# MoE dispatch in a hybrid encoder: experts' rows gathered by an indirect DMA and transposed, in place of TensorE products with a 0/1 matrix

## The chip, the cores and the metric

The kernel runs on one NeuronCore of a Trainium2 chip. The metric is the device time of one execution in microseconds. The core has five engines that run side by side and meet through semaphores: TensorE (PE; its weight loads are shown apart as PEld), VectorE (DVE), ScalarE (ACT), GpSimd (POOL) and SyncE (SP, which here only issues DMAs).

## The reference

Two post-norm layers on an input of 256 tokens by 1024 features. Layer 0 is attention with a spatial gate and then a dense SwiGLU; layer 1 is a state-space mixer (S5) and then a mixture of experts. Only the last part is touched:

```python
def moe_swiglu(x, router_w, w_gate, w_up, w_down):
    t = x.reshape(-1, D)
    logits = jnp.dot(t, router_w)
    top_val, top_idx = lax.top_k(logits, TOP_K)          # top 2 of 8
    top_w = jax.nn.softmax(top_val, axis=-1)
    combine = jnp.einsum('tk,tke->te', top_w, jax.nn.one_hot(top_idx, N_EXPERTS))
    out = jnp.zeros_like(t)
    for e in range(N_EXPERTS):
        out = out + combine[:, e:e + 1] * swiglu(t, w_gate[e], w_up[e], w_down[e])
    return out.reshape(Bsz, S, D)
# swiglu(x) = (silu(x @ w_gate) * (x @ w_up)) @ w_down, hidden width 2816; x <- LayerNorm(alpha * x + out)
```

The output must agree with a float32 computation.

## The kernel before

**Turns.** The kernel does not run every expert on all tokens. Each expert gets one turn, in which up to 128 of its tokens (rows) go through its weights. Turns 1 to 8 are the eight experts; up to three more turns take what is over 128 rows for an expert, and they are skipped at run time where no expert has so many. On these data none is run.

**A turn.** The hidden width of 2816 is cut into 11 chunks of 256 columns, numbered 0 to 10. Each chunk has three weight tiles (items) of 128 x 2048 float32, 1 MB each: two for gate and up (the two halves of the contraction), one for down. SP loads them from DRAM into a ring of 11 slots (`mem`). To keep float32 accuracy at the speed of the fp32r format every operand is split into a high and a low part: ACT casts an item into `wh` (L615), DVE writes the rest `mem - wh` into `wl` (L637), and `products` on PE issues three matmuls for each tile of 128 x 512 (L564 to L566: high by low, low by high, high by high). `wh` and `wl` have one buffer for each of the three items of a chunk, so ACT's cast of an item waits until PE has used the same item of the chunk before (semaphores `gu_used`, `down_ok`).

**The order on PE inside a turn** (`swiglu_pe`): gate and up of chunk c, then down of chunk c-1, then two transposes of `h` of chunk c (L583, `turn_h`); chunks 2 to 10 are a loop (`pe.Fori`). Before the down of chunk c, ACT must have cast its item and the transposed `h` (`hTh`), and DVE must have written `wl` and `hTl`. In the turn's first chunk, after gate and up, the outputs of the turn before are added back to their tokens: `scatter`, eight matmuls of 128 x 512 (L967, L968).

**The end of a turn** (`before_last`, between the transposes of chunk 10 and the down of chunk 10, which has no gate and up before it): PE transposes the weighted choice matrix of this turn for the scatter (L978, two), takes each row's weight with two products of one column (L980), and then does the `gather` of the next turn (L954). `pg` is a matrix of 256 tokens by 128 rows that has a 1 where the token is the expert's row; DVE builds it from positions (`tokens_hot`, L1587, after chunk 6). For each of 8 slices of 128 features PE multiplies `x_tok` by `pg`, over two halves of the tokens: 16 float32 products of 128 x 128, which put the chosen rows, already transposed, into two PSUM banks (5 and 7). A float32 product is two passes on PE, so the trace shows 32. ACT copies the banks to `xh` (L1179), DVE writes the low part `xl` (L1446), and gate and up of the next turn multiply these.

**What sets the order around the change.** The instruction streams of the engines are written out by hand; each engine runs its own in order. There is no scheduler.

Of the kernel before, what the change touches and what calls it, by code (L numbers as in the profile page):

```python
# [9 lines left out]
P = 128  # L10
D = 1024
KT = D // P
SEQ = 256
MT = SEQ // P
# [11 lines left out]
NCH = FF // FC  # L26
NE = 8
# [4 lines left out]
PER = 3  # L32
# [6 lines left out]

NOV = 2 * SEQ // (P + 1)  # L40
TURNS = 1 + NE + NOV
ALPHA = (2.0 * 2) ** 0.25
EPS = 1e-5
NEG = -1e30
# [44 lines left out]
def build(nc, a, out):  # L89
    with ExitStack() as ctx:  # L90
# [4 lines left out]
        def sbuf(name, shape, dt=F32):  # L95
            return ctx.enter_context(nc.sbuf_tensor(name, [P] + list(shape), dt))
# [41 lines left out]
        over_i = sbuf("over_i", [2 + NOV], I32)  # L138
        top_i = sbuf("top_i", [MT, 8], U32)
        iota8, iotaP = sbuf("iota8", [NE]), sbuf("iotaP", [P])  # L140
        tri, ones = sbuf("tri", [P]), sbuf("ones", [P])
        pw_i = sbuf("pw_i", [NT], I32)

# [2 lines left out]
        pgc = xTf[:, 2 * P:4 * P].rearrange("z (m n) -> z m n", m=MT)  # L146
        scat = nc.alloc_sbuf_tensor_at("scat", [P, MT, P], F32R, offset=xT_base + 16 * P)

        y_hi = nc.alloc_sbuf_tensor_at("y_hi", [P, 2, D // 2], F32R, offset=xT_base + 24 * P)
        y_lo = sbuf("y_lo", [4, D // 2], F32R)  # L150
        yl = y_lo[:].rearrange("z a b -> z (a b)").rearrange("z (k n) -> z k n", k=KT)
# [95 lines left out]
        def dram(name, shape):  # L247
            return nc.dram_tensor(name, shape, F32, kind="Internal").ap()

        q_d = dram("q_d", (KT, L * 2 * PR, 2, P))  # L250
        w1_d = dram("w1_d", (KT, P, 16 * P))
        w2_d = dram("w2_d", (KT, P, 2 * 2 * PR * (L + 1) * CG))
        t_d = dram("t_d", (KT, P, 8 * P))
# [12 lines left out]
            hot_ok gath_ps xe_hi xe_lo scat_ps scat_sb y_hi_ok y_lo_ok put_ps acc_ok sel_ok rank_ps route_ok   # L266
            u_ps u_sb wk_in0 wk_in1 wk_in2 wk_in3 wk_in4 wk_in5 wk_in6 wk_in7 t_in t_used
            s_sb fix_ok sr_ok y_ps y_g yt_ps yt_sb
            rt_ps gap_ok gap_exp w_ok over_ok pos_ok out_sent wk_used""".split()
        s = {n: sem(n) for n in names}  # L270
        slot_full = [sem(f"slot_full{i}") for i in range(R)]
# [35 lines left out]
        def _(sp):  # L307
# [5 lines left out]
                sp.dma_start(w_in_v[:, :, cols], a["w_in"].rearrange("z (k n) -> z k n", k=KT)[:, :, cols]  # L313
                             ).then_inc(s[f"win_in{n}"], 16)
            sp.dma_start(wr_sb[:].rearrange("z k e -> z (k e)"), a["w_router"]).then_inc(s["eye_in"], 16)
            for dst, n in ((iota8, "iota8"), (iotaP, "iotaP"), (tri, "tri")):
                sp.dma_start(dst[:], a[n]).then_inc(s["eye_in"], 16)
            sp.dma_start(pick[:].rearrange("z a b n -> z (a b n)"), a["pick"]).then_inc(s["eye_in"], 16)
            for dst, n in ((sguT.rearrange("z a b -> z (a b)"), "sguT"), (sgub, "sgub"),
# [133 lines left out]
        def _(pool):  # L453
# [69 lines left out]
            ln_params(2)  # L523
            ln_params(3)

            for m in range(MT):
                pool.tensor_scalar(res[:, m], x_tok[:, m], ALPHA, None, ALU.mult).then_inc(s["acc_ok"], 2)
            pool.wait_ge(s["rt_ps"], MT)
# [25 lines left out]
                    pstep(pool.tensor_tensor(mt, src, hot.unsqueeze(1).to_broadcast([P, MT, NE]), ALU.mult))  # L554
                    total(dst[:, :, 1 + NE + i:2 + NE + i], mt)
            pstep(pool.tensor_scalar(posx[:, :, 1 + NE:TURNS], posx[:, :, 1 + NE:TURNS], -float(P), None, ALU.add))
            pool.tensor_copy(over_i[:], nf[:, 0:2 + NOV]).then_inc(s["over_ok"], 1)

# [32 lines left out]
                                  (wh[:, 2, w], wl[:, 2, w]), start and t == 0, stop and t == SUB - 1)  # L593
            mm.then_inc(s["down_ok"], 1)

        def swiglu_pe(pe, turn, after_first, before_last):
            n = turn * NCH
            gate_up(pe, n)
            after_first()
            turn_h(pe, n)  # L600
            gate_up(pe, n + 1)
            down(pe, n, True, False)
            turn_h(pe, n + 1)
            with pe.Fori(2, NCH) as c:
                gate_up(pe, c + n)
                down(pe, c + (n - 1), False, False)
                turn_h(pe, c + n)
            before_last()
            down(pe, n + (NCH - 1), False, True)

# [6 lines left out]
        def swiglu_act(act, turn, uses):  # L617


            n = turn * NCH  # L620
            for c in range(NCH):
                for part in range(PER):

                    cc = c + (1 if part < 2 else 0)
                    i = cc * PER + part
                    split_hi(act, n + cc, part, (MOE_ITEM0 + i) % R, uses(i))
                    if part == 0:
                        act.wait_ge(s["gu_used"], 2 * (n + c) + 2)
                        act.wait_ge(s["h_ok"], n + c)
                        act.activation(sg[:, 0, :], ps[:, 4, 0:FC], ACT.Silu).then_inc(s["silu_ok"], 1)  # L630
                    elif part == 2:
                        act.wait_ge(s["tr_ps"], n + (c + 1))
                        act.copy(hTh[:].rearrange("z t n -> z (t n)"), ps[:, 6, 0:FC]).then_inc(s["hT_hi"], 1)

        def split_lo(dve, n, j, slot):
            dve.wait_ge(s["gu_hi" if j < 2 else "dn_hi"], 2 * n + (j + 1) if j < 2 else n + 1)
# [32 lines left out]
        def _(pe):  # L669
# [167 lines left out]
            def group_tokens():  # L837

                pe.wait_ge(s["xT_sb"], 12)
                pe.wait_ge(s["eye_in"], 80)  # L840
                for gg in range(2):
                    for jj in range(2):
                        for q in range(4):
                            for jq in range(4):
                                o = 32 * q
                                mm = pe.matmul(ps[32 * jq:32 * jq + 32, q, gg * SEQ:(gg + 1) * SEQ],
                                               pick[o:o + 32, gg, jj, :], x2T[o:o + 32, :, 2 * jq + jj, :],
                                               start=jj == 0, stop=jj == 1)
                mm.then_inc(s["u_ps"], 1)
# [85 lines left out]
            pe.sem_inc(s["gu_used"], 2 * NCH)  # L935
            for n in ("tr_ps", "down_ok"):
                pe.sem_inc(s[n], NCH)
            pe.wait_ge(s["eye_in"], 64)
            turn_x(None, 4, logits)

            pe.wait_ge(s["sel_ok"], 1)
# [3 lines left out]
            pe.matmul(ps[:, 7, 2 * NE:3 * NE], ones[:], sel[:, 0], start=True, stop=False)  # L945
            pe.matmul(ps[:, 7, 2 * NE:3 * NE], ones[:], sel[:, 1], start=False, stop=True).then_inc(s["rank_ps"], 1)

            def gather(turn):

                pe.wait_ge(s["hot_ok"], turn)  # L950
                for b, k0 in ((5, 0), (7, KT // 2)):
                    for k in range(k0, k0 + KT // 2):
                        for m in range(MT):
                            mm = pe.matmul(ps[:, b, (k - k0) * P:(k - k0 + 1) * P], x_tok[:, m, k * P:(k + 1) * P],  # L954
                                           pg[:, m, :], start=m == 0, stop=m == MT - 1)
                    mm.then_inc(s["gath_ps"], 1)
# [14 lines left out]
            def expert_pe(turn):  # L971
                pe.wait_ge(s["xe_lo"], 2 * turn)

                def before_last():
                    pe.wait_ge(s["acc_ok"], 4 * turn + 4)

                    for m in range(MT):
                        pe.transpose(ps[:, 2, m * P:(m + 1) * P], pgc[:, m, :], ident[:])  # L978
                    for m in range(MT):
                        mm = pe.matmul(ps[:, 2, MT * P:MT * P + 1], pgc[:, m, :], combx[:, m, bass.ds(turn, 1)],  # L980
                                       start=m == 0, stop=m == MT - 1)
                    mm.then_inc(s["scat_ps"], 1)
                    gather(turn + 1)

                swiglu_pe(pe, turn, lambda: scatter(turn), before_last)

            pe.wait_ge(s["route_ok"], 1)
            gather(1)
            with pe.Fori(1, 1 + NE) as turn:
                expert_pe(turn)  # L990
            pe.wait_ge(s["over_ok"], 1)
# [696 lines left out]
def layouts(inp):  # L1688
# [50 lines left out]
    o["pick"] = c(np.tile(pick.reshape(32, -1), (4, 1)))  # L1739
    o["eye16"] = c(np.tile(np.eye(CG, dtype=np.float32), (8, 1)))  # L1740
    o["iota8"] = c(np.tile(np.arange(NE, dtype=np.float32), (P, 1)))
    o["iotaP"] = c(np.tile(np.arange(P, dtype=np.float32), (P, 1)))
    o["tri"] = np.triu(np.ones((P, P), np.float32), 1)
    pos = np.arange(SEQ, dtype=np.float32)
# [19 lines left out]
```

## Time and profile before

| | us |
|---|---|
| median of 3 runs | 1411.13 (1408.43 to 1412.29) |
| profiled execution, its own time | 1409.12 |
| its span, first to last instruction | 1407.2 |
| PE busy | 1241.5 (88%) |
| DVE busy | 1108.5 (79%) |
| ACT busy | 757.1 (54%) |
| POOL busy | 109.6 (8%) |
| DMA, whole span | 406.64 MB, mean 289 GB/s |

How to read it: the rows further down come from one profiled execution, with times in us from the start of the span. The eight experts' turns fill the span from about 584 us to 1387 us; before that stand layer 0 and the S5 part, after it the last layer norm and the store. "PEclk" is the clock that TensorE was granted, where 1.00 is 2.4 GHz and 0.50 is 1.2 GHz. A piece in square brackets, as in [0.25 <-DVE hTl L652], is the idle time of that engine just before the instruction and the instruction that ended it. Durations of matmuls overlap: the rate at which PE goes on is the distance from start to start.

### The profile page before, as it was taken

Reading aid. Unit: us, or ns where it says so; the run is one execution under the profiler, and the core shown is the slowest. Engines: PE = TensorE matmul, PEld = TensorE weight load, DVE = VectorE, ACT = ScalarE, POOL = GpSimd, SP = SyncE. Lnnn points to the kernel's source line nnn. Section 1 sums busy time; section 2 is a strip of 40 time slices with the busy share of each in tenths; the row PEclk is TensorE's granted clock in tenths of the full one; section 3 lists DMA queues with packets and bytes.
Section 4 is the critical chain, followed back from the end, with each engine's and each line's share of the span. In section 5 each row is a group of like instructions: output and inputs, shape, how many; then the busy total and the mean of one; then the engine's idle time right before and its main releaser. Section 6 shows DMA issues by size and latency. Waiting matters only on the chain.

```text
span 1407.2 us, 18719 instructions
## 1 busy us (share of the span) xinstructions
PE 1241.5 (88%) x6818; PEld 994.2 (71%) x6818; DVE 1108.5 (79%) x1138; ACT 757.1 (54%) x739; POOL 109.6 (8%) x125
## 2 busy tenths in 40 slices
PE   6938699989566596899999999999999999999994
PEld 3533577778455475788888888888888888888883
DVE  8375889987544537499799899898897997997996
ACT  1241333343111444377677677676776776776772
POOL 0313710000000001640000000000000000000000
PEclk9979899999765588799999999999999999999997
DMA  8445689998697454299799799799799797897960
GB/s 319 134 181 90 223 295 332 284 331 281 202 384 303 184 209 165 71 377 366 304 378 363 299 376 369 297 368 371 306 373 369 294 377 313 358 363 301 379 239 31
DMA packets 73501, 406.64 MB, mean 289 GB/s; under 512 B 8816, under 2 KB 23920, under 8 KB 27888
## 3 DMA queue, kind: packets, MB, share of 16 engines
q1 hardware_dynamic: 67824, 376.69, 69.2%
q0 software_dynamic: 5632, 29.37, 7.3%
q8 instruction: 27, 0.44, 0.1%
q14 instruction: 18, 0.15, 0.0%
HBM read 382.43 MB, written 23.59 MB: 289 GB/s over the span
## 4 chain that ended last, share of the span: by engine, by line
PE 68%; DVE 16%; issue 5%; DMA 5%; ACT 5%; SPq 1%; DVEq 0%; ACTq 0%
PE ps L564 19%; PE ps L566 19%; PE ps L565 19%; DVE mem L1210 6%; PE ps L706 3%; DVE ffn_wl L1439 2%; DMA mem<-in_ffn_w 2%; ACT wh L615 2%; PE ps L861 2%; PE ps L583 1%; DVE res L1217 1%; DMA mem<-in_s_bt 1%; PE ps L768 1%; DVE sg L1210 1%; DMA mem<-in_w_in 1%
## 5 line engine op out<-in xcount | busy, mean ns | idle before, releaser
L637 DVE TENSOR_TENSOR wl<-mem,wh 128x2048 fp32r<-128x2048 f32 x266 | 609.4, 2294 | 73.4 <-ACT wh L615 72.4
L615 ACT CAST wh<-mem 128x2048 fp32r<-128x2048 f32 x266 | 507.7, 1912 | 127.4 <-PE ps L566 127.3
L564 PE MATMUL ps<-wh,xl 128*128 128x512 f32 x704 | 281.4, 400 | 2.9 <-DVE xl L1446 1.6
L566 PE MATMUL ps<-wh,xh 128*128 128x512 f32 x704 | 274.9, 390 | 0.0
L565 PE MATMUL ps<-wl,xh 128*128 128x512 f32 x704 | 274.2, 390 | 0.0
L564 PEld LDWEIGHTS ps<-wh,xl 128*128 128x128 f32 x704 | 132.1, 188 | 29.8 <-issue 4.7
L566 PEld LDWEIGHTS ps<-wh,xh 128*128 128x128 f32 x704 | 132.1, 188 | 28.6
L565 PEld LDWEIGHTS ps<-wl,xh 128*128 128x128 f32 x704 | 132.4, 188 | 25.3
L564 PE MATMUL ps<-wh,hTl 128*128 128x512 f32 x352 | 137.9, 392 | 2.0 <-DVE hTl L652 2.0
L566 PE MATMUL ps<-wh,hTh 128*128 128x512 f32 x352 | 137.3, 390 | 0.0
L565 PE MATMUL ps<-wl,hTh 128*128 128x512 f32 x352 | 137.0, 389 | 0.0
L1090 ACT CAST ffn_wh<-mem 128x2048 fp32r<-128x2048 f32 x33 | 62.9, 1909 | 66.1 <-DMA mem<-in_ffn_w 34.3
L1439 DVE TENSOR_TENSOR ffn_wl<-mem,ffn_wh 128x2048 fp32r<-128x2048 f32 x33 | 79.5, 2414 | 23.3 <-ACT ffn_wh L1090 22.1
L1210 DVE TENSOR_TENSOR mem<-mem 128x1024 f32<-128x1024 f32 (+7 forms) x81 | 72.6, 896 | 10.9 <-DMA mem<-in_s_bt 5.0
L564 PEld LDWEIGHTS ps<-wh,hTl 128*128 128x128 f32 x352 | 66.0, 188 | 17.0 <-DVE hTl L652 3.5
L566 PEld LDWEIGHTS ps<-wh,hTh 128*128 128x128 f32 x352 | 66.1, 188 | 13.8
L565 PEld LDWEIGHTS ps<-wl,hTh 128*128 128x128 f32 x352 | 66.1, 188 | 13.5
L564 PE MATMUL ps<-ffn_wh,ffn_xl 128*128 128x512 f32 x176 | 72.9, 414 | 1.4 <-DVE ffn_xl L1446 1.4
L630 ACT ACTIVATE sg<-ps 128x256 f32<-128x256 f32 x88 | 33.9, 385 | 70.7 <-PE ps L566 70.7
L565 PE MATMUL ps<-ffn_wl,ffn_xh 128*128 128x512 f32 x176 | 70.6, 401 | 0.0
L566 PE MATMUL ps<-ffn_wh,ffn_xh 128*128 128x512 f32 x176 | 70.4, 400 | 0.0
L1210 DVE TENSOR_TENSOR mem<-ps,mem 128x1152 f32<-128x1152 f32 (+1 forms) x48 | 46.1, 960 | 5.7 <-DMA t_d<-mem 4.4
(237 smaller groups left out, 1524.3 us busy)
## 6 DMA issues: line engine op xcount, KB each, us to landing
mem<-in_moe_w SPq DMA_DIRECT2D x266, 1024.0 KB, 6.7
mem<-in_ffn_w SPq DMA_DIRECT2D x33, 1024.0 KB, 8.8
w_d<-mem SPq DMA_DIRECT2D x8, 1152.0 KB, 8.4
mem<-w_d SPq DMA_DIRECT2D x8, 1152.0 KB, 6.2
mem<-q_d POOLq DMA_DIRECT2D x8, 1024.0 KB, 17.5
mem<-in_s_bt POOLq DMA_DIRECT2D x8, 1024.0 KB, 10.9
w_d<-mem POOLq DMA_DIRECT2D x8, 1024.0 KB, 9.7
mem<-w_d SPq DMA_DIRECT2D x8, 1024.0 KB, 8.3
```

Source lines behind the costliest of these rows:

```text
L564: pe.matmul(o, ll, rh, start=start, stop=False)
L565: pe.matmul(o, lh, rl, start=False, stop=False)
L566: return pe.matmul(o, lh, rh, start=False, stop=stop)
L583: mm = pe.transpose(ps[:, 6, t * P:(t + 1) * P], h[:, 0, t * P:(t + 1) * P], ident[:])
L615: act.copy(wh[:, j, :], ring[:, slot, :]).then_inc(s["gu_hi" if j < 2 else "dn_hi"], 1)
L630: act.activation(sg[:, 0, :], ps[:, 4, 0:FC], ACT.Silu).then_inc(s["silu_ok"], 1)
L637: dve.tensor_tensor(wl[:, j, :], ring[:, slot, :], wh[:, j, :].bitcast(F32), ALU.subtract).then_inc(s["gu_lo" if j < 2 else "dn_lo"], 1)
L706: mm = pe.matmul(bank(4 * m + n, PROJ_N), xT[:, k, m * P:(m + 1) * P], w_in_v[:, k, n * PROJ_N:(n + 1) * PROJ_N], start=k == 0, stop=k == ...
L861: mm = pe.matmul(ps[64 * g2:64 * g2 + 64, 6 + k % 2, ((d * 2 + ri) * PR + p) * NC:((d * 2 + ri) * PR + p + 1) * NC], w1_at(k)[:, w + 64 * ...
L1090: act.copy(ffn_wh[:, j, :], ring[:, j, :]).then_inc(s["ffn_gu_hi" if j < 2 else "ffn_dn_hi"], 1)
L1210: step(dve.tensor_tensor(o, x, y, op))
L1439: dve.tensor_tensor(ffn_wl[:, j, :], ring[:, j, :], ffn_wh[:, j, :].bitcast(F32), SUB_).then_inc(s["ffn_gu_lo" if j < 2 else "ffn_dn_lo"], 1)
```

## The change

Tokens are written to DRAM once, before the turns (`xs_d`, 1 MB, one DMA of POOL). In each turn, after the transposes of chunk 7, PE multiplies `pg` by the token numbers `tok_i` (two products of one column, four passes), which gives for each of the next turn's 128 rows the number of its token; ACT copies the numbers to `got_i` as integers; POOL issues an indirect DMA that fetches these 128 rows of 4 KB from `xs_d` into `got` (512 KB); and at the turn's end, where the 16 products stood, PE waits for the DMA and transposes the eight slices of `got`. To make a place for the new products after chunk 7, the loop over chunks 2 to 10 is cut in two, 2 to 7 and 8 to 10. The first turn's rows are still gathered by the products (`gather_first`).

```diff
+MID = 8
...
+        got = mem[:, R * ITEM + 2 * PER * ITEM + 2 * KT * P:][:, 0:D]
+        got_i = sbuf("got_i", [1], U32)
...
+        xs_d = dram("xs_d", (SEQ, D))
...
-            for dst, n in ((iota8, "iota8"), (iotaP, "iotaP"), (tri, "tri")):
+            for dst, n in ((iota8, "iota8"), (iotaP, "iotaP"), (tri, "tri"), (tok_i, "tok_i")):
                 sp.dma_start(dst[:], a[n]).then_inc(s["eye_in"], 16)
...
+            pool.dma_start(xs_d.rearrange("(m p) d -> p m d", p=P), x_tok[:]).then_inc(s["xs_out"], 16)
             for m in range(MT):
                 pool.tensor_scalar(res[:, m], x_tok[:, m], ALPHA, None, ALU.mult).then_inc(s["acc_ok"], 2)
...
-            pool.tensor_copy(over_i[:], nf[:, 0:2 + NOV]).then_inc(s["over_ok"], 1)
+            pstep(pool.tensor_copy(over_i[:], nf[:, 0:2 + NOV]))
+            pool.sem_inc(s["over_ok"], 1)
+
+            def fetch(turn):
+
+                pool.wait_ge(s["got_ok"], turn)
+                pool.indirect_dma_start(got, None, xs_d, bass.IndirectOffsetOnAxis(got_i[:], 0)
+                                        ).then_inc(s["got_in"], 16)
+
+            pool.wait_ge(s["xs_out"], 16)
+            for turn in range(1, 1 + NE):
+                fetch(turn)
...
-            with pe.Fori(2, NCH) as c:
-                gate_up(pe, c + n)
-                down(pe, c + (n - 1), False, False)
-                turn_h(pe, c + n)
+            for lo, hi in ((2, MID), (MID, NCH)):
+                with pe.Fori(lo, hi) as c:
+                    gate_up(pe, c + n)
+                    down(pe, c + (n - 1), False, False)
+                    turn_h(pe, c + n)
+                if hi == MID:
+                    at_mid()
             before_last()
             down(pe, n + (NCH - 1), False, True)
...
                         act.copy(hTh[:].rearrange("z t n -> z (t n)"), ps[:, 6, 0:FC]).then_inc(s["hT_hi"], 1)
+                        if c == MID - 1:
+                            act.wait_ge(s["idx_ps"], turn)
+                            act.wait_ge(s["got_in"], turn * 16 - 16)
+                            act.copy(got_i[:], ps[:, 3, 0:1]).then_inc(s["got_ok"], 1)
...
-                    gather(turn + 1)
-
-                swiglu_pe(pe, turn, lambda: scatter(turn), before_last)
+                    pe.wait_ge(s["got_in"], turn * 16)
+                    for b, k0 in ((5, 0), (7, KT // 2)):
+                        for k in range(k0, k0 + KT // 2):
+                            mm = pe.transpose(ps[:, b, (k - k0) * P:(k - k0 + 1) * P], got[:, k * P:(k + 1) * P], ident[:])
+                        mm.then_inc(s["gath_ps"], 1)
+
+                def at_mid():
+                    pe.wait_ge(s["acc_ok"], 4 * turn + 4)
+                    pe.wait_ge(s["hot_ok"], turn + 1)
+                    for m in range(MT):
+                        mm = pe.matmul(ps[:, 3, 0:1], pg[:, m, :], tok_i[:, m:m + 1], start=m == 0, stop=m == MT - 1)
+                    mm.then_inc(s["idx_ps"], 1)
+
+                swiglu_pe(pe, turn, lambda: scatter(turn), at_mid, before_last)
 
             pe.wait_ge(s["route_ok"], 1)
-            gather(1)
+            gather_first()
```

The instructions on PE from the transposes of chunk 10 to the down of chunk 10, in the kernel before. `combx` are the rows' weights, `xT` the memory in which `pg` lies, `ps` is PSUM, `mem` the large buffer that holds the ring and, in the changed kernel, `got`.

```order
L583 MATMUL ps<-ident,h 128x128 [waits h_ok]
L583 MATMUL ps<-ident,h 128x128
L604 REGISTER_ALU
L604 COMPARE_AND_BRANCH
L975 ISA
L978 MATMUL ps<-ident,xT 128x128 [waits acc_ok]
L978 MATMUL ps<-ident,xT 128x128
L980 REGISTER_ALU
L980 MATMUL ps<-combx,xT 128x1
L980 ISA
L980 MATMUL ps<-combx,xT 128x1
L950 REGISTER_ALU
L954 MATMUL ps<-xT,x_tok 128x128 [waits hot_ok]
L954 MATMUL ps<-xT,x_tok 128x128 x15
```

The same place on PE in the changed kernel, from the loop's end on (its line numbers are its own):

```order
L627 COMPARE_AND_BRANCH
L1007 MATMUL ps<-ident,xT 128x128 [waits acc_ok]
L1007 MATMUL ps<-ident,xT 128x128
L1009 REGISTER_ALU
L1009 MATMUL ps<-combx,xT 128x1
L1009 ISA
L1009 MATMUL ps<-combx,xT 128x1
L1012 REGISTER_ALU
L1015 MATMUL ps<-ident,mem 128x128 [waits got_in]
L1015 MATMUL ps<-ident,mem 128x128 x7
```

Sixteen products have given way to eight transposes that wait for the DMA; what stands ahead of them has stayed.

The new seam on PE in the changed kernel, between the transposes of chunk 7 and gate and up of chunk 8 (L592 to L609 belong to `gate_up` and `down`):

```order
L605 MATMUL ps<-ident,h 128x128 [waits h_ok]
L605 MATMUL ps<-ident,h 128x128
L627 REGISTER_ALU
L627 COMPARE_AND_BRANCH
L1019 ISA
L1020 REGISTER_ALU [waits acc_ok]
L1022 MATMUL ps<-tok_i,xT 128x1 [waits hot_ok]
L1022 MATMUL ps<-tok_i,xT 128x1
L627 UNCONDITIONAL_BRANCH
L627 ISA
```

In the kernel before, only the two transposes and the loop's own branch stand at this place.

## Rows read from the trace of the kernel before

**Rows 1.** The page: span, and the granted clock in 40 equal slices (tenths).
```profile
span 1407.2 us, 18719 instructions
PEclk9979899999765588799999999999999999999997
```
**Rows 2.** Windows of one turn each (columns named by the first line).
```profile
core 0: us, PE busy (x) PEld busy (x) DVE busy (x) ACT busy (x) POOL busy (x), PEclk, DMA share, GB/s
682.00:782.10 100.10, 99.63 (x466) 82.02 (x465) 88.26 (x67) 71.67 (x60) 0.00 (x0) 1.00 0.87 346
...
1282.40:1382.40 100.00, 99.48 (x466) 81.88 (x465) 88.09 (x67) 71.62 (x60) 0.00 (x0) 1.00 0.66 262
```
**Rows 3.** Timeline of PE at turn 3's end: start, duration, instruction, idle before.
```profile
876.50 0.38 PE L583 MATMUL ps<-ident,h 128*128 128x128 f32 x2
876.72 0.38 PE L978 MATMUL ps<-ident,xT 128*128 128x128 f32 x2
876.93 0.50 PE L980 MATMUL ps<-combx,xT 128*128 x4
877.30 3.82 PE L954 MATMUL ps<-xT,x_tok 128*128 128x128 f32 x32
881.37 0.50 PE L564 MATMUL ps<-wh,hTl 128*128 128x512 f32 x1 [0.25 <-DVE hTl L652]
```
**Rows 4.** Timeline of DVE at the same place.
```profile
876.20 2.29 DVE L637 TENSOR_TENSOR wl<-mem,wh 128x2048 fp32r<-128x2048 f32 x1 [0.37 <-ACT wh L615]
878.68 2.29 DVE L637 TENSOR_TENSOR wl<-mem,wh 128x2048 fp32r<-128x2048 f32 x1 [0.19 <-ACT wh L615]
880.89 0.42 DVE L652 TENSOR_TENSOR hTl<-ps,hTh 128x256 fp32r<-128x256 f32 x1
```
**Rows 5.** Timeline of ACT: chunk 7's end, and turn 3's end.
```profile
852.85 0.37 ACT L633 CAST hTh<-ps 128x256 fp32r<-128x256 f32 x1
...
876.75 1.90 ACT L615 CAST wh<-mem 128x2048 fp32r<-128x2048 f32 x1 [0.59 <-PE ps L566]
...
881.15 0.59 ACT L1179 CAST xh<-ps 128x512 fp32r<-128x512 f32 x1 [1.20 <-PE ps L954]
```
**Rows 6.** Timeline of PE's weight loads between chunks 7 and 8.
```profile
850.81 0.20 PEld L583 LDWEIGHTS ps<-ident,h 128*128 128x128 f32 x2 [0.29 <-DVE h L649]
851.36 0.19 PEld L564 LDWEIGHTS ps<-wh,xl 128*128 128x128 f32 x1 [0.35 <-issue]
```
**Rows 7.** Windows around pauses of PE in other stages (columns as in rows 2).
```profile
186.00:189.00 3.00, 3.00 (x15) 2.35 (x13) 2.96 (x3) 1.16 (x1) 0.00 (x0) 1.00 0.52 218
189.40:191.40 2.00, 0.14 (x1) 0.14 (x2) 1.78 (x5) 0.41 (x2) 0.33 (x1) 1.00 0.87 270
191.80:194.80 3.00, 3.00 (x9) 2.42 (x8) 2.85 (x3) 2.44 (x3) 0.00 (x0) 0.50 1.03 337
195.00:198.00 3.00, 3.00 (x15) 2.48 (x14) 3.00 (x3) 0.06 (x1) 0.00 (x0) 1.00 0.98 260
...
547.80:549.80 2.00, 0.00 (x0) 0.00 (x0) 1.77 (x4) 1.32 (x2) 0.00 (x0) 1.00 0.42 94
550.00:552.00 2.00, 0.00 (x0) 0.00 (x0) 1.83 (x6) 1.64 (x2) 0.00 (x0) 0.50 0.91 385
...
1385.00:1387.50 2.50, 0.00 (x0) 0.00 (x0) 1.28 (x1) 0.97 (x1) 0.00 (x0) 1.00 0.01 3
1387.70:1389.60 1.90, 1.90 (x8) 1.32 (x8) 0.00 (x0) 1.28 (x1) 0.00 (x0) 1.00 0.02 4
...
92.10:95.80 3.70, 3.70 (x18) 3.26 (x19) 3.11 (x5) 1.95 (x5) 0.00 (x0) 0.50 0.01 2
96.00:97.70 1.70, 1.52 (x11) 0.91 (x9) 1.41 (x3) 1.42 (x3) 0.00 (x0) 1.00 0.00 0
...
383.90:389.40 5.50, 5.50 (x13) 4.29 (x14) 0.15 (x1) 0.00 (x0) 0.00 (x0) 0.50 0.70 250
```
**Rows 8.** DMA issues of POOL: count, KB each, us to landing.
```profile
mem<-q_d POOLq DMA_DIRECT2D x8, 1024.0 KB, 17.5
...
lnp<-in_ln_b POOLq DMA_DIRECT2D x4, 512.0 KB, 9.3
```
**Rows 9.** Timeline ahead of the turns: POOL's wait.
```profile
570.02 0.31 POOL L529 MEMSET scat<- 128x256 f32 x1 [2.67 <-PE ps L930]
```

More of the change, by code:

```diff
@@ L140, in build @@
         iota8, iotaP = sbuf("iota8", [NE]), sbuf("iotaP", [P])
+        tok_i = sbuf("tok_i", [MT])
         tri, ones = sbuf("tri", [P]), sbuf("ones", [P])
@@ L268, in build @@
             s_sb fix_ok sr_ok y_ps y_g yt_ps yt_sb
+            idx_ps got_ok got_in xs_out
             rt_ps gap_ok gap_exp w_ok over_ok pos_ok out_sent wk_used""".split()
@@ L556, in _ @@
             pstep(pool.tensor_scalar(posx[:, :, 1 + NE:TURNS], posx[:, :, 1 + NE:TURNS], -float(P), None, ALU.add))
-            pool.tensor_copy(over_i[:], nf[:, 0:2 + NOV]).then_inc(s["over_ok"], 1)
+            pstep(pool.tensor_copy(over_i[:], nf[:, 0:2 + NOV]))
[7 more added lines that the diff above has]
+                fetch(turn)
+            n_over = pool.value_load(over_i[0:1, 0:1], min_val=0, max_val=NOV)
+            for i in range(NOV):
+                with pool.If(n_over > i):
+                    fetch(i + (1 + NE))
         def products(pe, o, lhs, rhs, start, stop):
@@ L594, in down, with swiglu_pe @@
             mm.then_inc(s["down_ok"], 1)
-        def swiglu_pe(pe, turn, after_first, before_last):
+        def swiglu_pe(pe, turn, after_first, at_mid, before_last):
             n = turn * NCH
@@ L839, in group_tokens @@
                 pe.wait_ge(s["xT_sb"], 12)
-                pe.wait_ge(s["eye_in"], 80)
+                pe.wait_ge(s["eye_in"], 96)
                 for gg in range(2):
@@ L937, in _ @@
                 pe.sem_inc(s[n], NCH)
-            pe.wait_ge(s["eye_in"], 64)
+            pe.wait_ge(s["eye_in"], 96)
             turn_x(None, 4, logits)
@@ L946, in _, with gather_first @@
             pe.matmul(ps[:, 7, 2 * NE:3 * NE], ones[:], sel[:, 1], start=False, stop=True).then_inc(s["rank_ps"], 1)
-            def gather(turn):
-                pe.wait_ge(s["hot_ok"], turn)
+            def gather_first():
+                pe.wait_ge(s["hot_ok"], 1)
                 for b, k0 in ((5, 0), (7, KT // 2)):
@@ L1741, in layouts @@
     o["iota8"] = c(np.tile(np.arange(NE, dtype=np.float32), (P, 1)))
+    o["tok_i"] = c(np.arange(SEQ, dtype=np.float32).reshape(MT, P).T)
     o["iotaP"] = c(np.tile(np.arange(P, dtype=np.float32), (P, 1)))
```

## The prediction, made before the changed kernel had run

> **What bounds the kernel now.** I read the page first, then windows of one turn each, then the timelines of PE, DVE and ACT around a turn's end and around the seam after chunk 7, and last the granted clock around every pause of PE. The span is 1407.2 us [rows 1]. From 682 us on the seven windows of a turn each read alike (the first and the last stand in [rows 2]): 100.0 to 100.1 us, PE busy 99.5 to 99.6 of them, clock 1.00, DVE 88, ACT 72, the DMA engines 0.87. So PE sets the pace, and the reader might expect that every product taken from PE shortens a turn. The place decides whether that is so. At the turn's end the gather starts at 877.30 and its 32 passes take 3.82 us, until 881.12; the down of chunk 10 then waits 0.25 us more, for hTl of DVE, and starts at 881.37 [rows 3]. DVE had no pause that the gather made: it wrote wl of one item from 876.20, of the next from 878.68 and hTl from 880.89 to 881.31 [rows 4]. Its second item waited for ACT's cast, which began at 876.75, released by PE's down of chunk 9, work that lies ahead of the gather [rows 5]. The 4.9 us from 876.50 to 881.37 are the time in which the last item is split, and the gather lies in their shadow. What waits for the gather itself is ACT's second copy of xh, 1.20 us, at 881.15 [rows 5]; its product, xl, is wanted only after the down of chunk 10.
>
> **The products removed, the transposes added.** The time taken from PE is 3.82 us a turn. Two transposes take 0.21 us from start to start (876.72 to 876.93 [rows 3]), so eight take 0.84: PE would be done at 877.30 + 0.84 = 878.14, with the drain 878.3, and would then stand idle until 881.37, for 3.1 us. The start of the down is hTl's and does not move. Gain: 0.00. Its bound, if the releaser had been the gather after all, is 3.82 - 0.84 = 3.0 us a turn, and on the other side nothing.
>
> **The new seam after chunk 7.** Four passes of one column each are added on PE. The same four for the weights take 876.93 to 877.30 = 0.37 us [rows 3]. They lie on the path, since PE is full there. In the kernel before, PE waits at just this seam for h (0.29 us) and then stands 0.35 us more, with nothing to wait for, before the first load of chunk 8 [rows 6]: that is the loop's branch, which shows because the queue had run empty. In the change a branch that ends the loop, four passes, and a branch into a second loop stand there. If the second branch is hidden under the four passes and the first costs what it does now, the price is 0.4 us; if the passes hide in the 0.35 us, nothing; if both branches show, 0.37 + 0.35 = 0.7 us. I take 0.4, eight times: 3.2 us (0 to 5.8). The wait for pg is none, as DVE builds it after chunk 6. ACT's copy of one column (with its wait) stands after hTh, 852.85 + 0.37 [rows 5]; ACT is idle 28 us of a turn [rows 2] and next waits for PE, so it costs nothing; were ACT late by it, the next cast would be late by some 0.2 us.
>
> **The indirect DMA.** ACT's copy ends near 853.5; PE wants the rows at 877.30, so 24 us are there. The trace has no indirect DMA. Nearest rows: POOL's 512 KB land in 9.3 us, its 1 MB with repeated rows in 17.5 us [rows 8]. I take 10 us, hidden; both ends are below 24. It adds 0.5 MB to the 33 MB of a turn, which moves the DMA share from 0.87 to 0.88; nothing on PE waits for weights there. POOL does nothing else in a turn [rows 2], so nobody stands behind its waits.
>
> **The edits ahead of the turns.** POOL issues the 1 MB store before it scales the tokens; it waited 2.67 us for PE afterwards [rows 9], which hides an issue. The semaphore for the overflow is now sent one step later, and the first to need it, DVE after chunk 6, is far off. SP loads one more small constant behind the input weights, which PE needs only for the router. All nothing; uncovered, they would cost half a microsecond each, once.
>
> **The clock.** This is the term that decides. A turn's end now has 3.1 us in which PE does nothing, after 1.8 us of thin work (twelve transposes, four passes of one column). Now PE is never idle there and the clock is 1.00 in every turn [rows 2]. Pauses elsewhere show what the clock does. PE ran full to 189, had next to nothing (0.14 us busy) from 189.4 to 191.4, and from 191.8 to 194.8 the clock was at 0.50 (1.2 GHz), although PE worked there without a break; from 195.0 it was 1.00 again [rows 7]. With no work from 547.8 on, the clock was still 1.00 in the window to 549.8 and 0.50 in the next one. A pause that covers 1385.0 to 1387.5, with full work before and after, left it at 1.00 [rows 7]. I went through the whole trace in steps of half a microsecond: of 12 pauses of 2 us or more that began at full clock, 11 ended, or were followed within a microsecond, at half clock; of those of 1.7 us or less between dense work none did. So the new pause is of the kind that mostly, not always, drops the clock. I take 7 of 8 turns.
>
> The price of a drop: at half clock 9 matmuls fit where 15 do at full [rows 7], start to start 0.427 against 0.228 us, so that each microsecond of low clock under work loses 0.47 us. After the resumption the low clock lasted some 3.2 us in the case at 191.8 and some 5.5 us in the one at 383.9, where the pause before was longer [rows 7]. That is 1.5 to 2.6 us a drop; I take 1.7, nearer to the shorter, since the pause at 189.4 is the likest. Seven drops: 11.9 us. All of it is on the path: behind it PE is full up to the next seam, with no idle time that could take it up.
>
> **Sum.** 0 + 3.2 + 11.9 = 15.1 us on the profiled execution's 1409.12 (span 1407.2, 1.9 around it): 1424.2. The median of the runs shown is 2.0 above that execution, so I forecast 1426, slower by 1.1%.
>
> A rule of the Trainium skill bears on the 1.8 us of thin work. First the row: from 92.1 to 95.8 us PE ran nothing but transposes of 128 x 128 at half clock, and in the window from 96.0 on, still after transposes alone, the clock was 1.00 [rows 7]. So here transposes did bring the clock up. The page TensorE: Matmul & The Clock Gate, Part 4 (PE-mode transpose), has it that work in transpose mode does not count as PE being busy. By that rule every turn's end would be 4.9 us without work that counts, and all turns would drop; the row speaks against it.
>
> **The rivals.**
> - *The clock holds.* The transposes and products ahead and the down behind are enough, as at 1384.8 [rows 7]. Then only the seam is left: 1409.1 + 3.2 = 1412.3, on the scale of the median 1414.3, 0.23% up, which a measurement of this kernel does not tell from no change (it can tell about 0.3%). For it: that one pause, of the same kind and length. Against: the pause at 189.4, which was shorter and did drop the clock. It decides once fewer than one turn in eight drops. Chance 0.13.
> - *The gather was on the path.* Then each turn gains 3.0 - 0.4 = 2.6 us, eight turns 20.8, and the time is 1388 (1390 on the median's scale). It needs a turn's end in which the down follows the gather at once; the 0.25 us of wait for hTl in every turn speak against it. Chance 0.05.
> - *Every turn drops, and for longer.* If transposes do not hold the clock, eight drops at the long price of 2.1 to 2.6 us make 17 to 21 us, with the seam 20 to 24: 1431 to 1435 on the median's scale. The Trainium skill's rule above would have this outcome. Against it is the row at 92.1. Chance 0.12.
> - *The rows come late.* If the indirect DMA took 35 us, twice the slowest row of POOL, PE would wait 11 us a turn, 88 in all: 1514. For it: no row shows such a DMA. Chance 0.03.
>
> **How the numbers follow.** My forecast has the rest, 0.67, and by itself reaches from five drops of 1.5 us and a free seam (1409.1 + 7.5 = 1416.6, so 1418.6) to eight of 2.1 and a seam of 5.8 (1431.7, so 1433). The range that should hold 8 in 10 takes in the rival in which the clock holds: 1413 to 1433. Slower by over 0.3% has the forecast, the long drops, the late rows, in all 0.82, less 0.03 for mild cases: 0.79. Within 0.3%: 0.14. Faster: 0.07.
>
> **What would show it.** In the profile after: PE's down of chunk 10 released by hTl, with an idle time before it of about 3 us, not 0.25; the same 4.9 us from the transposes of h to it; windows from there to the scatter with a clock between 0.50 and 1.00 in most turns; turns of 101.5 to 102.5 us; the matmuls of the new seam 0.4 us; no wait of PE for the DMA. I am wrong if the clock reads 1.00 throughout the turns, if a turn is shorter than 100 us, or if PE's transposes are released by the DMA.

## The result, and the profile after

The changed kernel takes 1424.47 us in the median of 4 runs (1421.12 to 1427.92), the kernel before, on the same chip, 1410.06 us (4 runs, 1408.43 to 1412.29). The ratio is 1.0097, with a 95% interval from 1.0071 to 1.0123: slower by 1.0%. The profiled executions are 1421.12 us and 1409.12 us, 12.0 us apart.

From the page of the kernel after, to be laid beside [rows 1]: the span, busy times, granted clock by slice, and from its fifth and sixth parts the down matmul that follows the pause, and the new DMA.

```profile
span 1419.3 us, 18449 instructions
PE 1234.1 (87%) x6658; PEld 981.5 (69%) x6658; DVE 1110.2 (78%) x1138; ACT 755.1 (53%) x747; POOL 129.0 (9%) x134
PEclk9978899999755587899999999999999999999997
L586 PE MATMUL ps<-wh,hTl 128*128 128x512 f32 x352 | 141.0, 400 | 24.0 <-DVE hTl L681 24.0
L570 POOL DMA_INDIRECT mem<-xs_d,got_i x8 | 19.9, 2493 | 732.3 <-ACT got_i L662 732.3
```

PE has less to do and the kernel is longer. The 24.0 us ahead of the down matmul are eight waits of 3.0 us, each for hTl of DVE, where [rows 3] had 0.25. The slices of granted clock do not help here: in the 22 that lie after 650 us both pages read 9 almost throughout, since a dip of 3.4 us disappears in a slice of 35. Short windows are needed. Turns of the kernel after (from one copy of w_slot by ACT to the next; the columns are those of [rows 2]):

```profile
core 0: us, PE busy (x) PEld busy (x) DVE busy (x) ACT busy (x) POOL busy (x), PEclk, DMA share, GB/s
678.68:780.69 102.01, 98.92 (x444) 80.80 (x444) 88.23 (x67) 71.48 (x63) 2.57 (x1) 0.98 0.87 345
780.69:882.71 102.02, 98.94 (x444) 80.84 (x444) 88.22 (x67) 71.51 (x62) 2.54 (x1) 0.98 0.87 344
882.71:983.17 100.46, 97.38 (x444) 79.63 (x444) 88.23 (x67) 71.51 (x62) 2.55 (x1) 1.00 0.88 350
983.17:1085.15 101.98, 98.90 (x444) 80.79 (x444) 88.22 (x67) 71.50 (x62) 2.54 (x1) 0.98 0.86 344
...
781.00:782.90 1.90, 0.00 (x0) 0.00 (x0) 1.90 (x3) 0.83 (x2) 0.00 (x0) 1.00 1.02 431
783.00:784.40 1.40, 1.40 (x6) 1.18 (x7) 1.11 (x2) 0.00 (x0) 0.00 (x0) 1.00 0.72 181
784.50:787.85 3.35, 3.35 (x10) 2.61 (x9) 0.00 (x0) 0.63 (x1) 0.00 (x0) 0.50 0.97 401
788.00:789.40 1.40, 1.40 (x8) 1.15 (x7) 0.96 (x1) 0.33 (x1) 0.00 (x0) 1.00 1.04 439
...
883.00:884.90 1.90, 0.00 (x0) 0.00 (x0) 1.90 (x3) 0.86 (x2) 0.00 (x0) 1.00 1.02 431
885.10:889.50 4.40, 4.40 (x20) 3.59 (x21) 1.23 (x3) 1.12 (x1) 0.00 (x0) 1.00 0.86 330
...
1393.70:1396.70 3.00, 3.00 (x12) 2.17 (x12) 1.14 (x2) 0.00 (x0) 0.00 (x0) 1.00 0.02 5
```

There are seven such turns, and each begins with the pause of one turn's end; the eighth pause lies behind the last of them. Six take 101.98 to 102.12 us, in the mean 102.05, at a mean clock of 0.98; the third takes 100.46 us at 1.00. In the kernel before, the seven take 99.97 to 100.12, in the mean 100.08. The lower windows show where the difference lies. The pause around 782 is followed by 1.4 us at full clock, then by some 3.4 us at 0.50 (1.2 GHz), of which the third row holds 3.35 with 10 matmuls, and from 788 on by full clock again; the pause around 884, of the same length and with the same neighbours, is followed by full clock and 20 matmuls in 4.4 us. So one drop costs 102.05 - 100.46 = 1.59 us, and what every turn has costs 100.46 - 100.08 = 0.38 us. Six drops and seven seams are 9.5 + 2.7 = 12.2 us; the seven turns together grew from 700.54 to 712.74 us, by 12.2. The eighth turn's down also runs at full clock (the last row), so of eight pauses six dropped the clock. The stretches ahead of the first turn shown and behind the last changed by 0.3 us or less. That is the whole loss.

The turn's end that answers to [rows 3], and the seam that answers to [rows 6] (start, duration, instruction, idle before):

```profile
880.12 0.38 PE L605 MATMUL ps<-ident,h 128*128 128x128 f32 x2
880.34 0.38 PE L1007 MATMUL ps<-ident,xT 128*128 128x128 f32 x2
880.56 0.50 PE L1009 MATMUL ps<-combx,xT 128*128 x4
880.92 1.07 PE L1015 MATMUL ps<-ident,mem 128*128 128x128 f32 x8
885.00 0.50 PE L586 MATMUL ps<-wh,hTl 128*128 128x512 f32 x1 [3.00 <-DVE hTl L681]
...
854.12 0.20 PEld L605 LDWEIGHTS ps<-ident,h 128*128 128x128 f32 x2 [0.30 <-DVE h L678]
854.54 0.52 PEld L1022 LDWEIGHTS ps<-tok_i,xT 128*128 128x128 f32 x4 [0.23 <-issue]
854.98 0.19 PEld L586 LDWEIGHTS ps<-wh,xl 128*128 128x128 f32 x1
```

From the transposes of h to the down there are 4.88 us, as there were 4.87 in [rows 3]: the eight transposes have no wait ahead of them, and what they save has become pause. At the seam 0.23 us that wait for nothing in the trace stand ahead of the four passes, where [rows 6] had 0.35 ahead of chunk 8's first load, and nothing stands behind the passes. If these are the loops' branches, as the prediction reads them, the first shows and the second does not.

### The profile page after: what moved, and what is told of

Read it like the earlier page. It is cut to its first block, busy times and chain, and to the rows that moved or that the text cites. A ratio compares the mean times of both kernels' runs of the same rounds, so it can differ in the third digit from the quotient of the medians.

```text
span 1419.3 us, 18449 instructions
## 1 busy us (share of the span) xinstructions
PE 1234.1 (87%) x6658; PEld 981.5 (69%) x6658; DVE 1110.2 (78%) x1138; ACT 755.1 (53%) x747; POOL 129.0 (9%) x134
## 4 chain that ended last, share of the span: by engine, by line
PE 67%; DVE 17%; issue 5%; DMA 5%; ACT 5%; SPq 1%; DVEq 0%; ACTq 0%
PE ps L586 18%; PE ps L588 18%; PE ps L587 18%; DVE mem L1250 6%; PE ps L735 3%; DVE ffn_wl L1479 3%; ACT wh L640 2%; DMA mem<-in_ffn_w 2%; PE ps L890 2%; PE ps L605 1%; DVE res L1257 1%; PE ps L797 1%; SPq L387 1%; DMA mem<-in_s_bt 1%; DVE sg L1250 1%
## 5 line engine op out<-in xcount | busy, mean ns | idle before, releaser
L586 PE MATMUL ps<-wh,hTl 128*128 128x512 f32 x352 | 141.0, 400 | 24.0 <-DVE hTl L681 24.0
L588 PE MATMUL ps<-wh,hTh 128*128 128x512 f32 x352 | 141.0, 400 | 0.0
L587 PE MATMUL ps<-wl,hTh 128*128 128x512 f32 x352 | 140.5, 399 | 0.0
L570 POOL DMA_INDIRECT mem<-xs_d,got_i x8 | 19.9, 2493 | 732.3 <-ACT got_i L662 732.3
```

The source lines that it names most:

```text
L570: pool.indirect_dma_start(got, None, xs_d, bass.IndirectOffsetOnAxis(got_i[:], 0)).then_inc(s["got_in"], 16)
L586: pe.matmul(o, ll, rh, start=start, stop=False)
L587: pe.matmul(o, lh, rl, start=False, stop=False)
L588: return pe.matmul(o, lh, rh, start=False, stop=stop)
```

## The experiments

**Is it the pause that costs?** The theory has two parts, the clock (a pause that PE did not have) and the seam. Two kernels put products of 128 x 128 back into the pause, with no use for their result; all else is as in the changed kernel. fill12 has 12 of them (below), fill6 has 6. Every ratio below is to the kernel before, run beside the other on the same chip (medians 1409.77 to 1410.93 us). A rival would have it that the indirect DMA, or the missing products themselves, change the turn in some other way.

```diff
+                    for k in range(12):
+                        pe.matmul(ps[:, 3, 0:P], x_tok[:, 0, (k % KT) * P:(k % KT + 1) * P], pg[:, 0, :], start=True, stop=True)
```

> The changed kernel with twelve float32 products of 128x128 added on PE behind the eight transposes at each turn's end, into an unused PSUM bank and used by nothing. 24 passes at 3.82/32 = 0.12 us are 2.9 us, so PE's pause before the down of chunk 10 shrinks from 3.0 us to about 0.1 us; the DMA, the seam after chunk 7 and the extra ACT copy all stay. Theory 'clock': PE's clock reads 1.00 in every turn, and what is left over the kernel before is the seam, 8 x 0.4 = 3 us: 1412 to 1415 us. Rival 'DMA' (the indirect DMA, its descriptors and the 1 MB store slow the turns): the clock may mend, but the time stays near 1424. Rival 'seam' (loop split and index products cost about 1.5 us a turn): also 1424 or, as PE has more to do, above.

> As fill12 but with six products (12 passes, 1.4 us): PE's pause before the down of chunk 10 is about 1.6 us. Theory 'clock': pauses of 1.7 us or less did not drop the clock elsewhere in the trace, so the clock reads 1.00 in all or nearly all turn ends (none or at most two drop) and the time is 1412 to 1416. Rivals 'DMA' and 'seam': 1424.

Measured: fill12 1415.05 us (10 runs), 1.0033 times before, [1.0017, 1.0049]; fill6 1416.73 us (10 runs), 1.0038, [1.0024, 1.0051]. The down behind the filled pause, at fill12's third turn's end:

```profile
881.81 2.84 PE L1018 MATMUL ps<-xT,x_tok 128*128 128x128 f32 x24
884.97 0.50 PE L586 MATMUL ps<-wh,hTl 128*128 128x512 f32 x1 [0.31 <-DVE hTl L681]
```

and in fill6, with one whole turn:

```profile
784.07 0.50 PE L586 MATMUL ps<-wh,hTl 128*128 128x512 f32 x1 [1.65 <-DVE hTl L681]
...
681.33:781.79 100.46, 98.68 (x458) 81.03 (x457) 88.20 (x67) 71.49 (x62) 2.56 (x1) 1.00 0.90 353
```

The clock reads 1.00 in all seven turns of both, and these take 100.4 to 100.6 us, which is the one turn without a drop above. With more work on PE, the seven turns are together 9.6 us (fill12) and 9.8 us (fill6) shorter than in the changed kernel. fill6 still pauses for 1.65 us each turn and never drops. Its median is 5.8 us above before, where eight seams make 3.2 us, and 0.7 above the 1416 us that were expected at most. The excess is not in the turns, and I did not settle it. The stretch ahead of the first turn shown differs from kernel to kernel (it ends at 676.5 us in seam_only, at 678.7 in the changed kernel, at 682.1 in fill_transposes), so from here on the length of a turn is the sharper measure.

**How the pause's length matters.** fill3 has 3 of the products, and so a pause between those of fill6 and of the change.

> The changed kernel with three products (six passes, 0.7 us) behind the transposes at each turn's end: PE's pause before the down of chunk 10 is about 2.3 us, between the 3.0 us that dropped the clock in six of eight turn ends and the 1.65 us that never did. Theory 'the longer the pause, the more turn ends drop': one to four of the eight drop, each 1.6 us, so turns of either 100.4 or 102.0 us in the trace and 1414 to 1420 us in all. Rival 'a fixed limit between 2.3 and 3.0 us': none drops, 1413 to 1416. Rival 'a fixed limit below 2.3 us': all eight drop, 1425.

```profile
884.02 0.83 PE L1018 MATMUL ps<-xT,x_tok 128*128 128x128 f32 x6
887.18 0.50 PE L586 MATMUL ps<-wh,hTl 128*128 128x512 f32 x1 [2.33 <-DVE hTl L681]
...
782.83:884.90 102.07, 99.65 (x450) 81.51 (x450) 88.20 (x67) 71.47 (x62) 2.55 (x1) 0.98 0.87 344
884.90:985.29 100.39, 97.95 (x450) 80.39 (x450) 88.20 (x67) 71.51 (x63) 2.54 (x1) 1.00 0.88 350
```

Measured: 1423.65 us (4 runs), 1.0107, [1.0078, 1.0136], and six of the seven turns drop, at 102.04 to 102.07 us; the third, at 100.39, does not. That missed my expectation of one to four drops: shortening the pause from 3.00 to 2.33 us gave back nothing. So the theory that a longer pause drops more turns did not hold between these two lengths, and neither did a fixed limit, by which all or none would have dropped. In this program at this place, pauses of 0.3 and 1.65 us hold the clock in 7 turns of 7, those of 2.33 and 3.00 us in 1 of 7; in both kernels the eighth turn's down runs at full clock too.

**Do transposes hold the clock?** The same pause filled with 25 transposes by the identity.

```diff
+                    for k in range(25):
+                        pe.transpose(ps[:, 3, 0:P], x_tok[:, 0, (k % KT) * P:(k % KT + 1) * P], ident[:])
```

> The changed kernel with 25 transposes of 128x128 (3.0 us at 0.12) instead of products behind the eight transposes at each turn's end, into an unused bank. PE is busy to the down of chunk 10, but for nearly 5 us with transposes alone. Theory of the prediction (transposes hold the clock as products do): clock 1.00, turns of 100.4 us, 1412 to 1416 us. Rival, the rule of the Trainium skill, page TensorE: Matmul & The Clock Gate, Part 4, that work in transpose mode does not count as PE being busy: the clock drops in all eight turn ends, and for at least 1.6 us of loss each: turns of 102.0 us or more, 1424 us or above.

```profile
882.15 2.89 PE L1018 MATMUL ps<-ident,x_tok 128*128 128x128 f32 x25
885.31 0.53 PE L586 MATMUL ps<-wh,hTl 128*128 128x512 f32 x1 [0.26 <-DVE hTl L681]
...
682.10:782.49 100.39, 100.01 (x472) 82.36 (x471) 88.19 (x67) 71.48 (x62) 2.57 (x1) 1.00 0.89 350
```

Measured: 1415.65 us (7 runs), 1.004, [1.0017, 1.0062]. The clock is 1.00 in all seven turns, of 100.39 to 100.54 us: with the eight of the rows, some 3.7 us of nothing but transposes kept the clock as the products did. By the rule of the Trainium skill that the prediction weighed (TensorE: Matmul & The Clock Gate, Part 4: PE-mode transpose), fill_transposes should have dropped as the change does; the trace does not agree.

**The parts, one at a time.** dma_products is the changed kernel with DMA and seam, its rows fetched but not used, and the experts' rows made by the old products. seam_only is the kernel before with the split loop and the four passes, without DMA. transposes_only is the kernel before with the gather replaced by eight transposes of the first 128 tokens: no DMA and no seam; its experts from the second on work on those tokens' rows rather than on their own.

```diff
 dma_products, PE, against the changed kernel
-                    pe.wait_ge(s["got_in"], turn * 16)
...
-                            mm = pe.transpose(ps[:, b, (k - k0) * P:(k - k0 + 1) * P], got[:, k * P:(k + 1) * P], ident[:])
+                            for m in range(MT):
+                                mm = pe.matmul(ps[:, b, (k - k0) * P:(k - k0 + 1) * P], x_tok[:, m, k * P:(k + 1) * P],
+                                               pg[:, m, :], start=m == 0, stop=m == MT - 1)
 seam_only, PE, against the kernel before
-            with pe.Fori(2, NCH) as c:
+            for lo, hi in ((2, 8), (8, NCH)):
+                with pe.Fori(lo, hi) as c:
...
+                if hi == 8:
+                    at_mid()
 transposes_only, PE, against the kernel before
-                    gather(turn + 1)
...
+                            mm = pe.transpose(ps[:, b, (k - k0) * P:(k - k0 + 1) * P], x_tok[:, 0, k * P:(k + 1) * P], ident[:])
```

> The changed kernel, but the rows for the next turn are made by the sixteen products as before and the fetched rows are not used: store, seam, index copy and indirect DMA all run, and the turn's end has no pause. Theory 'clock': clock 1.00 in every turn, 1412 to 1415 us, the seam alone above the kernel before. Rival 'DMA': 1424, since the whole DMA work is there. Rival 'seam': 1424.

> The kernel before with the loop over chunks 2 to 10 split after chunk 7 and the two products of one column (four passes) put there, their result unused; no DMA, no copy, the gather by products as before. Theory 'clock' has 0.3 to 0.5 us a turn for this, 2.5 to 4 us in all: 1413, a ratio of 1.002 to 1.003, and turns of 100.4 to 100.5 us in the trace. Rival 'seam' has 1.5 us a turn: 1422. If the passes hide in the 0.35 us that the loop's branch takes there now: 1410 and turns of 100.05.

> The kernel before, but from turn 2 on the gather of sixteen products is replaced by eight transposes of the first 128 tokens, which need no DMA, no token numbers and no split loop; so the experts work on other rows than they should (the part of the computation that is changed). Theory 'clock': the pause of 3 us and the dropped clock are there in five to eight of the eight turn ends; 8 to 13 us over the kernel before, 1419 to 1423. Rivals 'DMA' and 'seam': neither is in this kernel, so its time is that of the kernel before, 1410, or below.

One turn of dma_products, then one of seam_only, then three of transposes_only, with its down at the ends of two turns and two windows of its longest:

```profile
681.95:782.32 100.37, 100.02 (x471) 82.44 (x470) 88.20 (x67) 71.68 (x63) 2.57 (x1) 1.00 0.88 350
```

```profile
676.51:776.97 100.46, 100.11 (x471) 82.44 (x470) 88.22 (x67) 71.61 (x61) 0.00 (x0) 1.00 0.87 345
```

```profile
681.29:781.32 100.03, 96.76 (x440) 79.21 (x440) 88.21 (x67) 71.43 (x61) 0.00 (x0) 1.00 0.88 346
781.32:882.97 101.65, 98.40 (x440) 80.35 (x440) 88.20 (x67) 71.45 (x61) 0.00 (x0) 0.98 0.86 341
...
984.67:1087.43 102.76, 99.49 (x440) 81.10 (x440) 88.20 (x67) 71.46 (x61) 0.00 (x0) 0.97 0.85 337
...
783.60 0.50 PE L564 MATMUL ps<-wh,hTl 128*128 128x512 f32 x1 [2.99 <-DVE hTl L652]
986.96 0.79 PE L564 MATMUL ps<-wh,hTl 128*128 128x512 f32 x1 [3.00 <-DVE hTl L652]
...
985.70:986.90 1.20, 0.00 (x0) 0.00 (x0) 1.20 (x3) 0.12 (x1) 0.00 (x0) 0.50 1.01 430
987.00:992.40 5.40, 5.40 (x13) 4.23 (x14) 1.09 (x2) 0.00 (x0) 0.00 (x0) 0.50 0.92 352
```

| kernel | median us (runs) | ratio to before, 95% | turns, us | turns with a drop |
|---|---|---|---|---|
| dma_products | 1415.24 (10) | 1.0026 [1.0011, 1.0041] | 100.37 to 100.44 | 0 of 7 |
| seam_only | 1414.00 (12) | 1.0029 [1.0013, 1.0045] | 100.45 to 100.50 | 0 of 7 |
| transposes_only | 1422.21 (4) | 1.0080 [1.0053, 1.0108] | 100.03 to 102.76 | 5 of 7 |

Three readings. The seam alone makes the turn 0.4 us longer, eight times 3.2 us, beside 3.4 between the medians. The indirect DMA costs the turns nothing: with it (dma_products) a turn is no longer than without it (seam_only), at a DMA share of 0.88 against 0.87. And transposes_only settles what the products themselves are worth at their old place: its two turns without a drop take 100.03 and 100.17 us, where the kernel before, with some 3 us more work on PE in each, takes 100.08. Taking them away gains nothing, and the pause that they leave, 3.0 us as in the changed kernel, drops the clock in five of seven turns, four times for 1.6 us and once for 2.7. That one time the low clock began within the pause, before 985.7, and lasted some 6.8 us, twice as long as in the others.

**Can the saving be had?** The pause exists because everything PE could do at the turn's end waits for the split of the last chunk's items. In reordered, PE's order is written anew: gate and up of the next expert's chunk 0 stand ahead of the down of chunk 10, the transposes of the rows stand ahead of the down of chunk 9, and the scatter of the expert before moves behind gate and up of chunk 1. ACT and DVE split the next rows during chunk 10, and scale the outputs during the next turn's chunk 0. reordered_products has the same order and makes the rows by the old products, with neither DMA nor seam. The core of it, on PE, against the changed kernel (left out, where the dots stand, are the waits and lines that keep their place, the seam, the eight transposes of `got`, and the transposes of `pgc` with the rows' weights):

```diff
             def expert_pe(turn):
...
+                n = turn * NCH
+                turn_h(pe, n)
+                gate_up(pe, n + 1)
+                scatter(turn)
+                down(pe, n, True, False)
...
+                gate_up(pe, n + (NCH - 1))
+                pe.wait_ge(s["got_in"], turn * 16)
...
+                down(pe, n + (NCH - 2), False, False)
+                turn_h(pe, n + (NCH - 1))
...
+                pe.wait_ge(s["xe_lo"], 2 * turn + 2)
+                gate_up(pe, n + NCH)
+                down(pe, n + (NCH - 1), False, True)
 
             pe.wait_ge(s["route_ok"], 1)
             gather_first()
+            pe.wait_ge(s["xe_lo"], 2)
+            gate_up(pe, NCH)
             with pe.Fori(1, 1 + NE) as turn:
                 expert_pe(turn)
```

> The changed kernel with another order at the turn's end: the fetched rows are transposed right behind gate and up of chunk 10, ACT and DVE make xh and xl there, and gate and up of the next turn's chunk 0 run between the transposes of h of chunk 10 and the down of chunk 10, as between any two chunks; the scatter moves behind gate and up of the next turn's chunk 1, and the scaled outputs (y_hi, y_lo) into the next turn's chunk 0. So PE has 5.5 us of work where it paused. By the theory 'clock' with the split of the last item as the thing that sets the pause: no pause, clock 1.00, a turn is PE's own work, 100.05 - 3.82 + 0.84 (products for transposes) - 0.25 (old pause) + 0.4 (seam) = 97.2 us, in all 8 x 2.8 = 23 us below the kernel before: 1385 to 1391. If DVE (88 us busy a turn) or ACT gets in the way of the new order, a turn stays at 98 to 100 us: 1394 to 1411.

> The same new order in the kernel before: products with the 0/1 matrix, no DMA, no seam. The products are now in PE's full stream instead of in the shadow of the last item's split, so what the new order fills is paid by nothing removed: a turn is 100.05 - 0.25 = 99.8 us, in all 2 us below the kernel before, 1406 to 1411. The difference to the reordered kernel with the DMA, 8 x (3.82 - 0.84 - 0.4) = 21 us, would be what the gather by DMA is worth where PE is the bound. If the new order by itself gained the time, this kernel would come to 1390 as well.

One turn of reordered, then PE and DVE at a turn's end:

```profile
684.58:781.48 96.90, 96.90 (x446) 79.72 (x445) 88.01 (x67) 71.46 (x62) 2.57 (x1) 1.00 0.92 363
...
779.11 0.38 PE L1035 MATMUL ps<-ident,xT 128*128 128x128 f32 x2
779.33 0.51 PE L1037 MATMUL ps<-combx,xT 128*128 x4
785.24 0.39 PE L585 MATMUL ps<-wh,hTl 128*128 128x512 f32 x1
...
777.24 1.28 DVE L1506 TENSOR_TENSOR xl<-ps,xh 128x512 fp32r<-128x512 f32 x2
778.84 4.54 DVE L669 TENSOR_TENSOR wl<-mem,wh 128x2048 fp32r<-128x2048 f32 x2 [0.31 <-ACT wh L639]
783.30 0.42 DVE L688 TENSOR_TENSOR hTl<-ps,hTh 128x256 fp32r<-128x256 f32 x1
```

and one turn of reordered_products:

```profile
683.98:783.19 99.21, 99.06 (x466) 82.02 (x465) 88.22 (x67) 71.52 (x61) 0.00 (x0) 1.00 0.88 349
```

Measured: reordered 1392.60 us (5 runs, 1388.40 to 1394.08), 0.9866 times before, [0.9842, 0.9890]; reordered_products 1410.27 us (12 runs), 1.0004, [0.9984, 1.0023]. PE is busy 96.90 of 96.90 us; hTl is ready at 783.72, and the down starts at 785.24 without a wait, because gate and up of the next expert lie between. Here the products are worth about what their duration says: 99.29 against 96.93 in the mean, 2.4 us a turn (3.0 for the products less the transposes, less the seam's 0.4, makes 2.6), and 17.7 us between the medians, where 21 were expected. The order alone is worth 0.8 us a turn, 5.5 in the seven, and does not show in the whole time: the first of the turns shown begins 5.0 us later than in the kernel before. The seven turns of reordered sum to 678.5 us, 22.1 less than before; the profiled executions are 1409.12 and 1394.0, only 15.1 apart. Of the other 7.0 us, 1.4 lie behind the last turn, and 5.6 ahead of the first, 1.9 of them a wait of PE for h with nothing else to do; the rest of it I have not divided. So the turn of 97.2 us that was expected came, and the time missed the 1385 to 1391 us by 1.6. reordered beats both kernels.

## Why the prediction was right, and where it was off

The forecast was 1426 us in a range of 1413 to 1433, and slower. The median is 1424.47. By its steps:

- *The gather lies in the shadow of the split.* Right. The 4.88 us from the transposes of h to the down have not moved, the pause is 3.00 us (3.1 forecast), and transposes_only shows the gain to be zero in turns whose clock held.
- *The seam.* Right at 0.4 us (0.38 in the changed kernel, 0.4 in seam_only). The rows agree with the mechanism taken, by which only the first of two branches shows: 0.23 us ahead of the passes, none behind them. That these idle times are branches is argued and not shown.
- *The indirect DMA.* Right. It lands in 10.3 us (median; 8.6 to 10.7 over the eight), where 10 had been taken from POOL's plain transfers [rows 8]; PE never waits for it. ACT's copy takes 0.16 us.
- *The clock.* The mechanism is right: the pause is followed by half clock in most turns, after which PE is full and nothing takes the loss up. The size was off, and this is the step that missed: seven drops at 1.7 us, 11.9, where the trace has six at 1.59, 9.5. The sum said 15.1 over the profiled execution, and 12.0 were measured. Of the 3.1 us between them the drop too many is 1.7, the price of the other six 0.7, and 0.5 is the seam, put at 3.2 where the seven turns show 2.7; the 0.2 left lie outside the turns. In each of the six drops the low clock lasted 3.4 us, and at the prediction's 0.47 us lost for each us of it that makes 1.6. The case at 191.8 [rows 7], taken for the likest, was as long: the clock was low from 191.5 to 194.9, where the prediction read some 3.2 us. Its price, 1.6, was the one to take. The forecast of the median came out nearer than its sum, since the median of the changed kernel lies 3.35 us above its profiled execution and that of before 0.9 us; that is no merit of the steps.
- *The rivals.* The clock holds: it did in two turns of eight, the third and the eighth, not enough, and fill12 and dma_products show what that rival would have cost had it held throughout (1415; 1414.3 forecast). Every turn drops, and for longer: one long drop, of 2.7 us, was seen in transposes_only, none in the changed kernel, and its premise on transposes fell with fill_transposes.

What stays open is why the same pause holds the clock in one turn and not in the next. In two kernels (the changed one and fill3) it was the third turn and the eighth, in transposes_only the first, the fifth and the eighth. There is an order in the traces that the experiments did not follow up. In the changed kernel the clock fell 1.1 and 1.5 us after the end of the first two pauses, not at all after the third, then 0.4, 0.8, 1.2 and 1.5 us after the next four, and not after the eighth. fill3 has 1.0, 1.4, none, 0.3, 0.7, 1.0, 1.4, none. The shortest of these delays, in the changed kernel behind the fourth pause, after which the down starts at 985.45:

```profile
985.45:985.75 0.30, 0.30 (x1) 0.30 (x2) 0.30 (x1) 0.00 (x0) 0.00 (x0) 1.00 0.97 410
986.00:989.20 3.20, 3.20 (x9) 2.43 (x9) 0.59 (x1) 0.00 (x0) 0.00 (x0) 0.50 0.85 307
```

The delay grows from turn to turn, and the clock holds where it would have grown further. That looks as if it counted where in time a pause falls, beside how long it is. No run here moves a pause in time without changing it, so this is not shown.

## What to carry to other kernels

Work taken from the busiest engine gains nothing where it lies in the shadow of another engine's chain: look at what releases the instruction behind it, not at the engine's share. On TensorE such a removal can cost, since the pause that it opens may be paid for in clock afterwards; price it from pauses of like length in the same trace. The saving came out only once other work was moved into the pause, so change the order first, and then take the work away.

## What the runs showed of the hardware that was not expected

- At one place in a turn a pause of 2.33 us dropped the clock in as many turns (6 of 7) as one of 3.00 us, and one of 1.65 us in none.
- In the changed kernel the low clock did not begin in the pause but 0.4 to 1.5 us after work had resumed, six times of six, and lasted 3.4 us each time: 1.00 from 783.00 to 784.40, 0.50 from 784.50 to 787.85, 1.00 from 788.00. In transposes_only it once began in the pause and lasted 6.8 us.
- 25 transposes of float32 in place of a pause kept the clock at 1.00 in 7 turns of 7, as products did.
- An indirect DMA of 128 rows of 4 KB landed in 10.3 us in the median (8.6 to 10.7), beside DMA traffic of some 345 GB/s, and kept POOL for 2.5 us; no turn grew by it.
